# First feed-forward product by Strassen's scheme in a two-layer diffusion trunk, on one core

**Profiler page.** The page is one execution under the profiler, slowest core; times in us unless marked ns, Lnnn a source line. Parts: engine busy times, 40 slices in busy tenths (PEclk is TensorE's granted clock), DMA queues, the critical chain, the costliest instruction groups (busy, mean ns, idle before and its releaser), DMA issues.

```text
span 2949.3 us, 61599 instructions
## 1 busy us (share of the span) xinstructions
PE 2796.9 (95%) x24828; PEld 2607.2 (88%) x24828; DVE 1288.0 (44%) x2071; ACT 726.1 (25%) x1571; POOL 1318.6 (45%) x1054
## 2 busy tenths in 40 slices
PE   6998999999999999999999888899999999999997
PEld 6988887888969999999999887778797999999997
DVE  5145545665756512121360555356575553212114
ACT  3133333442232210000123333334413212101011
POOL 2465543234416345454545655433242353544453
PEclk8999999999999999999999999999999999999998
DMA  5222223343324122222321223333222431222222
GB/s 232 67 81 93 98 101 132 125 136 106 107 87 166 58 79 78 73 74 76 109 101 65 87 91 105 120 105 105 78 80 96 140 125 60 77 73 78 72 78 79
DMA packets 79876, 286.98 MB, mean 97 GB/s; under 512 B 8338, under 2 KB 8340, under 8 KB 77972
## 3 DMA queue, kind: packets, MB, share of 16 engines
q1 hardware_dynamic: 77760, 273.44, 27.5%
q10 hardware_dynamic: 1588, 9.10, 0.8%
q0 software_dynamic: 288, 1.05, 0.1%
HBM read 252.62 MB, written 30.93 MB: 96 GB/s over the span
## 4 chain that ended last, share of the span: by engine, by line
PE 76%; DVE 10%; ACT 3%; issue 3%; DVEq 2%; DMA 2%; POOLq 1%; POOL 1%; ACTq 1%; SPq 0%
PE ps_G L824 37%; PE ps_GPM L824 26%; DVE small L2422 2%; DVE big L2440 2%; PE ps_M L1429 1%; PE ps_GPM L930 1%; PE ps_M L1152 1%; DMA ring<-in_W 1%; ACT big L1827 1%; POOLq L2689 1%; DVE outs L2163 1%; PE ps_M L1352 1%; ACT L1551 1%; DVEq L2439 1%; PE ps_M L824 0%
## 5 line engine op out<-in xcount | busy, mean ns | idle before, releaser
L2686 POOL CAST w_hi<-ring 128x1024 fp32r<-128x1024 f32 x292 | 307.3, 1052 | 1491.5 <-PE ps_GPM L824 597.3
L2688 POOL TENSOR_TENSOR w_lo<-ring,w_hi 128x1024 fp32r<-128x1024 f32 x292 | 722.7, 2475 | 44.1 <-issue 3.0
L824 PE MATMUL ps_G<-x_hi,w_hi 128*128 128x320 f32 x1696 | 561.9, 331 | 24.2 <-DVE h_lo L2106 10.0
L824 PE MATMUL ps_G<-x_hi,w_lo 128*128 128x320 f32 x1728 | 541.8, 314 | 1.3 <-issue 1.2
L824 PE MATMUL ps_G<-h_lo,w_hi 128*128 128x320 f32 x1568 | 491.1, 313 | 0.0
L824 PEld LDWEIGHTS ps_G<-x_hi,w_hi 128*128 128x128 f32 x1696 | 326.3, 192 | 43.5 <-issue 25.5
L824 PEld LDWEIGHTS ps_G<-x_hi,w_lo 128*128 128x128 f32 x1728 | 332.0, 192 | 0.4 <-issue 0.4
L824 PE MATMUL ps_GPM<-room_o,w_hi 128*128 128x320 f32 x1248 | 324.5, 310 | 0.0
L824 PE MATMUL ps_G<-room_o,w_hi 128*128 128x320 f32 x1200 | 315.1, 312 | 6.7 <-DVE room_o L2106 6.7
L824 PEld LDWEIGHTS ps_G<-h_lo,w_hi 128*128 128x128 f32 x1568 | 301.8, 192 | 1.9 <-issue 1.9
L824 PEld LDWEIGHTS ps_GPM<-room_o,w_hi 128*128 128x128 f32 x1248 | 221.2, 189 | 0.0
(11 more groups left out here) (532 smaller groups left out, 5245.4 us busy)
## 6 DMA issues: line engine op xcount, KB each, us to landing
ring<-in_W SPq DMA_DIRECT2D x384, 512.0 KB, 3.5
big<-projected_tiles SPq DMA_DIRECT2D x12, 1280.0 KB, 6.9
projected_tiles<-big SPq DMA_DIRECT2D x40, 320.0 KB, 3.5
projected_tiles<-outs SPq DMA_DIRECT2D x32, 320.0 KB, 4.3
big<-in_MODS SPq DMA_DIRECT2D x4, 2048.0 KB, 21.2
big<-projected_tiles SPq DMA_DIRECT2D x18, 320.0 KB, 4.7
x<-in_X SPq DMA_DIRECT2D x2, 2560.0 KB, 10.2
big<-in_FWD ACTq DMA_DIRECT2D x2, 1632.0 KB
```

Of the source, the lines that this page charges most:

```text
L824: m = pe.matmul(ap, w[wi][:, k, n0:n0 + width], acts[ai][k][:, a:b], start=(k == 0 and i == 0), stop=(k == chunks - 1 and i == 2))
L2686: nc.gpsimd.tensor_copy(hi, raw)
L2688: nc.gpsimd.tensor_tensor(wlo[:, slot * UNIT:(slot + 1) * UNIT], raw, hi.bitcast(F32), ALU.subtract)
```

**Timings so far.**

| what | value |
|---|---|
| time, median of 3 runs | 2952.92 us (2951.55 to 2963.68) |
| the profiled execution: its time, its span | 2951.07 us, 2949.3 us |
| mean granted TensorE clock | 0.972 |
| DVE, ACT, POOL busy | 1288.0, 726.1, 1318.6 us |
| weight units streamed | 384 of 512 KB, 3.5 us from issue to landing (median) |

**Computes.**

```python
hffn = rmsnorm(x, lp['norm2_g']) * (1 + sc2) + sh2
gate, up = jnp.split(hffn @ lp['w_ffn_in'], 2, axis=-1)
x = x + g2 * ((jax.nn.silu(gate) * up) @ lp['w_ffn_out'])
```

**Change tried.** For one pair, gate and up tile together are a 256 x 1024 matrix times 1024 x 640 activations. The change cuts weights into quarters (a11, a12: the gate tile's channels 0 to 511 and 512 to 1023; a21, a22: those of the up tile) and activations into quarters (channels by halves, tokens by halves), and makes seven products of 128 x 512 by 512 x 320 in Strassen's scheme (Winograd's form), where eight stood. Each is a block of 4 chunks x 3 matmuls in one half bank. The blocks of a pair come in the order "1276345". Their weights are:

- "1" a11, "2" a12, "5" a21+a22, "4" a22: "1", "2" and "4" as they land, "5" as left in place by the sums for "7"
- "7" a11-a21 (and a21 becomes a21+a22), "6" (a21+a22)-a11, which takes a11's place, "3" a12 minus that

VectorE makes these sums in the ring (`weight_sums`), ScalarE rounds each block (`high`), GpSimd subtracts (`low`). High and low parts lie in four rooms, so block i waits until block i-4 has been used. The seven activation operands (three of them quarters as they are, four differences) are made once per layer behind `norm2`, with their own high and low parts of 128 x 1280. Behind TensorE, ScalarE copies block "1" out of its bank, VectorE adds the others (`gathered`), ScalarE takes SiLU of the two gate halves, VectorE multiplies. All 22 pairs are written out without loops; the first two pairs are interleaved block by block. A ring slot of a first product is now freed by GpSimd's low part of block "5" (`shared_used`). GpSimd, which split the first product's units during the phase before, now makes only the first five blocks' low parts there. Squares for the next `norm1` go to another room, and the second product has its own third room for high parts.

The core of the diff:

```diff
-            ("f1_0", 4, "wwww"), ("f2_0", 2, "wwww"), ("f1_1", 4, "wwww"), ("f2_1", 2, "wwww"),
+            ("f1_0", 4, "ssss"), ("f2_0", 2, "wwww"), ("f1_1", 4, "ssss"), ("f2_1", 2, "wwww"),
...
+KINDS = "1276345"
+BLOCKS = [(p, kind) for kind in KINDS for p in (0, 1)] + [(p, kind) for p in range(2, FT) for kind in KINDS]
+ROOMS = 4
...
 TensorE
+                def block_products(i, fl=None, ks=range(4)):
+                    p, kind = BLOCKS[i]
+                    hi, lo, _ = block_halves(i)
+                    w = [room[:, :].rearrange("p (k n) -> p k n", k=4) for room in (hi, lo)]
+                    pe.wait_ge(block_lo.sem, block_lo.at(L, i + 1))
+                    for k in ks:
+                        for j, (wi, bi) in enumerate(((0, bhi), (0, blo), (1, bhi))):
+                            m = pe.matmul(half_bank(p, kind), w[wi][:, k, :], chunks_of(bi[kind])[:, k, :],
+                                          start=k == 0 and j == 0, stop=k == 3 and j == 2)
...
+                    if ks[-1] == 3:
+                        m.then_inc(block_used.sem, 1)
...
                     if g == 0:
-                        products(f"f1_{g}", L, 0, h_f, ready=(hf_split.sem, hf_split.at(L, 0)))
-                    with pe.Fori(1 if g == 0 else 0, n // 2) as i:
-                        products(f"f1_{g}", L, i, h_f)
+                        turns = [block_turn(i) for i in range(4)]
+                        for k in range(4):
+                            for j in range(2):
+                                pe.wait_ge(hf_split.sem, hf_split.at(L, 2 * k + j + 1))
+                                for i in (2 * j, 2 * j + 1):
+                                    block_products(i, turns[i], range(k, k + 1))
+                        for i in range(4, 14):
+                            part, count = B_READY[BLOCKS[i][1]]
...
+                    for i in range(14 if g == 0 else n0, n1):
+                        block_products(i, block_turn(i))
...
 ScalarE, at the end of block at-1
+                            if kind == "1":
+                                copy_first(p)
+                            if kind == "2":
+                                gate_first(p)
+                            if kind == "5":
+                                gate_second(p)
+                        if at - 2 >= n0 and BLOCKS[at - 2][1] == "5":
+                            act_high(BLOCKS[at - 2][0])
+                        for i in blocks_at(at, g):
+                            high(i)
...
 VectorE
+                    if kind == "7":
...
+                        tt(plain_low(i), a11, a21, ALU.subtract)
+                        dve.drain()
+                        tt(a21, a21, a22, ALU.add)
+                        dve.drain().then_inc(block_sum.sem, 1)
+                    if kind == "6":
+                        dve.wait_ge(block_lo.sem, block_lo.at(L, BLOCK_NO[p, "1"] + 1))
+                        tt(a11, a21, a11, ALU.subtract)
+                        dve.drain().then_inc(block_sum.sem, 1)
...
+                    if kind == "4":
+                        tt(up, half_bank(p, "4"), up_b, ALU.add).then_inc(half_turn(p, "4", L)[2], 1)
+                        dve.drain()
+                        dve.wait_ge(gate_silu.sem, gate_silu.at(L, GATE_NO[p, "2"]))
+                        tt(gate, gate, up, ALU.mult)
...
+                        if at - 1 < n1:
+                            gathered(at - 1)
+                        if n0 <= at - 2 < n1 and BLOCKS[at - 2][1] == "5":
+                            act_product(BLOCKS[at - 2][0])
+                        if n0 <= at - 3 and BLOCKS[at - 3][1] == "5":
+                            act_low(BLOCKS[at - 3][0])
+                        for i in blocks_at(at, g):
+                            weight_sums(i)
...
 GpSimd
+                def low(i):
...
+                    pool.wait_ge(block_hi.sem, block_hi.at(L, i + 1))
+                    nc.gpsimd.tensor_tensor(lo[:, :], block_source(i, L), hi[:, :].bitcast(F32), ALU.subtract
+                                            ).then_inc(block_lo.sem, 1)
+                    if kind == "5":
+                        pool.drain().then_inc(shared_used, 2)
...
+                    split_phase(f"f2_{g}", 2, L, first=True, room=third_f)
```

More of the change, by code:

```diff
@@ L1499, in _ @@
                     pe.sem_inc(passed, 1)
[L1500 to L1503 removed]
+                    pe.wait_ge(act_ready.sem, act_ready.at(L, first + n - 1))
+                    late_product(f"f2_{g}", L, 0, n, first + n)
+                    for i in range(2):
                         for t in range(2 * (1 - i), 4):
[L1505 removed]
@@ L1507, in _ @@
-                    for i in range(2):
-                        residual_tiles(i)
+                            one_product(f"f2_{g}", t, L, i, act_f, n, room=third_f if (i, t) == (0, 2) else None)
                 sum_squares("norm1", L + 1)
@@ L2616, in _, with residual @@
                 dve.sem_inc(passed, 1)
-                def residual(phase, step, mod_at, done=None, norm=None):
+                def residual(phase, step, mod_at, done=None, norm=None, ahead=None):
                     for t in range(4):
+                        if ahead is not None and t == 3:
+                            ahead()
                         def add(ap, a, z, q):
@@ L2689, in split, with split_phase @@
                     pool.drain().then_inc(unit_split, 1)
-            def split_phase(phase, times, layer, first=False):
+            def split_phase(phase, times, layer, first=False, room=third):
                 kinds = PHASE_AT[layer, phase][2]
@@ L2695, in split_phase @@
                     split(phase, units[0:2], layer, 0)
-                    split(phase, units[2:3], layer, 0, room=third)
+                    split(phase, units[2:3], layer, 0, room=room)
                     split(phase, units[3:], layer, 0)
@@ new lines, in b_low @@
+                def b_low(kind, src, count):
+                    pool.wait_ge(b_hi.sem, b_hi.at(L, count))
+                    nc.gpsimd.tensor_tensor(chunks_of(blo[kind]), src, chunks_of(bhi[kind]).bitcast(F32), ALU.subtract
+                                            ).then_inc(b_lo_pool.sem, 1)
+                for i in range(5):
+                    low(i)
+                for k in range(4):
+                    for j, kind in enumerate("57"):
+                        pool.wait_ge(hf_hi.sem, hf_hi.at(L, 2 * k + j + 1))
+                        first, second = (hv[:, k, HALF:NT], hv[:, k, 0:HALF]) if j == 0 else (hv[:, 4 + k, HALF:NT], hv[:, k, HALF:NT])
+                        nc.gpsimd.tensor_tensor(b_plain[kind][:, k, :], first, second, ALU.subtract
+                                                ).then_inc(t_pool.sem, 1)
@@ new lines, in _ @@
+                pool.drain()
+                b_low("3", hv[:, 4:8, HALF:NT], 1)
+                for i in range(5, 10):
+                    low(i)
+                for g, (first, n) in enumerate(F_GROUPS):
+                    n0, n1 = group_blocks(g)
+                    if g:
+                        for i in early_blocks(g):
+                            low(i)
+                    for at in range(5 if g == 0 else n0 + 1, n1 + 1):
+                        for i in blocks_at(at, g):
+                            low(i)
+                            if i == 11:
+                                b_low("5", b_plain["5"], 5)
+                    split_phase(f"f2_{g}", 2, L, first=True, room=third_f)
```

368 lines of the change are left out of this document (300 added, 68 removed).

**Forecast.** TensorE's matmul count bounds it, with no spare in VectorE's and GpSimd's exclusive work. Per layer -23.5 + 18 x 1.4 + 3 = +4.7, both +9.4, forecast 2962 us; own range 2942 to 2980, full range 2908 to 3000.

**After the run.** The edit cost 1.2% of the run time.

The changed kernel takes 2987.31 us (median of four, 2978.77 to 2990.66) beside 2952.24 (2948.51 to 2963.68) before: ratio 1.0115, 95% interval 1.0095 to 1.0134, so 1% slower. The profiled execution has 2987.88 us (span 2986.0) against 2951.07 before.

A forecast was written before the change was run, and what follows sets the result against it.

The forecast's parts named there:

- rival (2): At a pair change GpSimd wins the 6.07 us tie with VectorE: 2.1 us lost per pair, 2988 us; chance 0.24.
- What bounds it, and what is removed: Feed-forward part: only the number of matmuls counts; a pair has 84 instead of 96, 12.32 us against 14.08.
- What is added: Per pair: GpSimd 9.0 us, ScalarE 6.5, VectorE 7.8; VectorE's two-SBUF-input operations don't run beside GpSimd.
- The sum of 13.5 us: Per pair, GpSimd's 9.0 us plus VectorE's 4.5 with two SBUF inputs, for 12.3 of TensorE: no spare.
- the walk: Step by step from block "4" to the next pair's "6": if VectorE is first at 6.07, "6" starts 1.13 us late.
- The backlog: GpSimd ends some 1.2 us into the next round and holds up the product, 0.3 more; 1.4 us per pair taken.
- The start: First blocks of each layer's feed-forward part: block five waits for an operand; the start eats 15 of 38.7 us, bounds 11 and 22.
- The rest at nothing: Weight stream, SP's wait for GpSimd's last split of a pair, and the other rooms: no cost.
- a lost cover: If the weight stream's cover goes, each late unit costs its landing, 3.5 us.
- Group ends: GpSimd splits the second product's first unit late: about 1 us at each of 3 groups, 0 to 2 each.
- rival 3: Stalls bring TensorE's clock down: 2.7 us per drop, one per two pairs 59 in all, 3022 us; chance 0.04.
- The signs: Inside a first product: pairs 13.5 to 14 us, TensorE waiting before "6" or "3", sums over 1 us, block five some 20 us behind.

The follow-up runs named there:

- the last version: Changed kernel with earlier sums, the last operand's split on VectorE, and products and activations in PSUM banks except in pairs 0 and 1: 2930.4 us, ratio 0.9929.

**Why the prediction was right and where it was wrong.**

The time, 2987, is 25 us above the forecast and outside its own range (2942 to 2980), though inside the full one. Faster, same, slower stood at 0.32, 0.32, 0.36; it is slower. The number is that of rival (2), the reason is not.

- **What bounds it, and what is removed.** Right: a pair without loss takes 12.27 us (12.32 by the count), seen where a group starts.
- **What is added.** Right: GpSimd's 128x512 subtractions have a median of 1.29 us (1.29 from the earlier trace rows), VectorE's unblocked sums 0.69 (0.68). The exclusion read from the earlier trace rows is what makes the change slower: with it taken out of the four sums alone the kernel is 40 us faster, and no slower than before. With it taken out of the products and the split instead, and the sums made earlier, pairs take 12.3 to 12.5; in the order as written they take 13.45. No run took it out of all seven in the order as written, so it is not shown that the exclusion alone, whatever the order, makes the whole loss. The sum of 13.5 us ("about 12" with handovers) came out as 12.7 us of a pair's 14.15: it said that there was no spare, but not how long a pair would be; the walk did.
- **The walk, "6" 1.13 late.** Right: at the first change in a group a pair takes 13.5, 1.2 over the 12.3. The Trainium skill, SBUF — State Buffer, section "Who interferes with whom", has the first to issue block the other for its whole instruction. The trace agrees but for some 0.15 us: a blocked sum ends 0.54 us behind GpSimd and takes 0.69 alone. Here VectorE came 0.17 us before GpSimd (1112.96 and 1113.13) and won, so rival (2) was not this run.
- **The backlog, 0.3 more, 1.4 us per change.** This term was too small, and is the first step that failed. A settled pair is 14.15; by the table 30 us in 17 changes per layer, 1.75 to 1.83 each. I let the backlog hold up one product; in the trace it also delays the low part of "7" (0.3 before "7") and adds 0.2 before "6". 17 x 0.35 to 0.43 is +5.9 and +7.3 us per layer. The mechanism stands, the size was half.
- **The start.** Up to the ninth block it came as predicted: block five 20.68 us behind the first matmul (21.5), 96 matmuls by 31.80 (31.8). But I let the rest run at the steady rate with one more loss of 1.4. It lost 11.5 and 9.4, +10.1 and +8.0: the second step that failed, and the larger one. "The rest at nothing" is where it failed: SP's slots wait for GpSimd, and at the start GpSimd was behind its 1280-column split. The prediction named the price of a lost cover (3.5 us per landing) without asking when it is lost. That is not all of the loss: with sums that can't be blocked it is 4.9 and 3.0 us smaller, where the prediction had put one change of pair at 1.4. Moving the split took back 3.7 and 1.5 us, and put part of the wait on a bank that VectorE frees late; in the last version two waits for banks, of 2.4 to 2.6 us each, make up 5 us of the 7.1 and 8.5 that are left. With the 15 up to there the start ate 25 us in the first layer, the mark that I gave for being wrong.
- **Group ends.** Right: 1.04 us each (1 predicted).
- **The clock (rival 3).** Once, in the first layer, clock 0.51 for 6.9 us behind the start's waits; about 3.4 us of the start's loss. Inside the pair shown it stayed at 1.00 with TensorE busy 12.88 of 14.15.
- **The signs.** Pairs are 14.15 (13.5 to 14 predicted), TensorE waits for GpSimd before "6" once per pair, and block five comes 20.68 us behind the first. The four sums take 0.95 us in the mean, not over 1: only those for "6", at 1.42, are often blocked.

The sum, +4.7 per layer, becomes 4.7 + 5.9 + 10.1 = 20.7 and 4.7 + 7.3 + 8.0 = 20.0, against 21.3 and 20.3 measured.

**What to carry to other kernels.**

Here a cut of the bounding engine's work was worth only what two helpers that exclude each other allowed. Add up VectorE's operations with two SBUF inputs and GpSimd's operations as if they were one engine; if the sum comes near the new period, move one input of VectorE's into PSUM and look at the order. In this kernel neither was enough alone (2972.6 with the banks, 2953.7 with the order and the moved split, 2952 before), and together they gave 2930.4. Walk the first rounds, where buffers are still being filled, as carefully as the steady one, and follow each buffer to the instruction that frees it, in its engine's order. An operation put earlier in one queue can arrive later, if another engine's queue stands behind what it displaced.

**What the runs showed of the hardware.**

A VectorE operation with one input in PSUM took 686 to 691 ns in all of 88 cases, those beside GpSimd among them, even where both started within 0.01 us; with both inputs in SBUF the sum for "6" took 1655 ns in the median (least 692). That in-place operations on a bank (0.50 us for 320 columns) cost as little as those from SBUF (0.49, unblocked) I had not expected either. The price that showed was how long a bank is held: 7.3 to 8.6 us of TensorE, once per layer, where the first pairs are interleaved.
